# All weight splits on VectorE, and a ring of seven raw-weight slots in memory freed from the descriptor area

### Which function is being tuned?

```python
for l in range(DEPTH):                                   # DEPTH 2, D_MODEL 1024, SEQ 1024
    sh1, sc1, g1, sh2, sc2, g2 = jnp.split(c_act @ ada_w[l] + ada_b[l], 6, axis=-1)
    h = _modulate(_rmsnorm(x, norm_mix[l]), sh1, sc1)
    if l < N_A_LAYERS:
        y = _hgrn2_mixer(h, hg_w_in[l], hg_w_out[l], hg_g_norm[l], lbs[l])
    else:
        y = _swa_sink_mixer(h, k_band, v_band, sw_w_q[b], sw_b_q[b], sw_w_o[b], sw_sinks[b])
    x = x + g1[:, None, :] * y
    h = _modulate(_rmsnorm(x, norm_mlp[l]), sh2, sc2)
    x = x + g2[:, None, :] * (jnp.square(jax.nn.relu(h @ mlp_w1[l])) @ mlp_w2[l])   # 1024 -> 4096 -> 1024
    if l == N_A_LAYERS - 1:
        k_band, v_band = _shared_kv(x, c_act, kv_ada_w, kv_ada_b, kv_norm, kv_w, kv_b)
return _rmsnorm(x, final_norm)
```

### Which lines change?

GpSimd's loop over `POOL_UNITS` goes, and so do VectorE's skip of these units and its wait for them. VectorE splits units 29 to 36 in its own order: after each `both` of the tiles 8 to 15 it calls `lo_upto` for the unit five ahead. The ring of raw slots has seven places instead of four. Their 12 KB in each partition come from the area for the descriptors of GpSimd's loads, set to 4,096 bytes.

```diff
-RAW, SPLIT = 4, 5
+RAW, SPLIT = 7, 5
...
-POOL_UNITS = (PARTS["g"] + SPLIT, PARTS["out"] + SPLIT)
...
-                for u in range(*POOL_UNITS):
-                    eng.wait_ge(hi_done, u + 1)
-                    eng.wait_ge(lo_done, u)
-                    eng.tensor_tensor(w_lo[:, u % SPLIT, :], raw_place(u), w_hi[:, u % SPLIT, :].bitcast(f32),
-                                      ALU.subtract).then_inc(lo_done, 1)
-
...
-                    if v == POOL_UNITS[0]:
-                        nxt[0] = POOL_UNITS[1]
-                        continue
-                    if v == POOL_UNITS[1]:
-                        eng.wait_ge(lo_done, v)
...
             for i in range(HEADS, HEADS + GATES_FIRST):
                 both(i, qg[:, i, :])
+                lo_upto(PARTS["q"] + i + SPLIT)
...
                     t = HEADS + GATES_FIRST + GATES_LATE.index(i)
                     both(t, qg[:, t, :])
+                    lo_upto(PARTS["q"] + t + SPLIT)
...
-    nc = bacc.Bacc("TRN2", target_bir_lowering=False, num_devices=1)
+    nc = bacc.Bacc("TRN2", target_bir_lowering=False, num_devices=1, dynamic_dma_scratch_size=4096)
```

### What does the profiler show before the change?

The page is one execution under the profiler, slowest core; times in us unless marked ns, Lnnn a source line. Parts: engine busy times, 40 slices in busy tenths (PEclk is TensorE's granted clock), DMA queues, the critical chain, the costliest instruction groups (busy, mean ns, idle before and its releaser), DMA issues.

```text
span 829.2 us, 9592 instructions; the slowest of 8 cores (822.2 to 829.2 us)
## 1 busy us (share of the span) xinstructions
PE 695.3 (84%) x3520; PEld 587.2 (71%) x3520; DVE 584.0 (70%) x906; ACT 405.7 (49%) x602; POOL 87.4 (11%) x124
## 2 busy tenths in 40 slices
PE   4199789999979979787967999999959576988793
PEld 1088467888657769776867999999948464765572
DVE  1995466665677574699559799888777837678683
ACT  4652661133442147722356566645446544766580
POOL 0001002212112220242000000011100310000000
PEclk9578778888989978977979999999979688999998
DMA  8974066788576876431016377799953856678820
GB/s 269 337 227 140 0 203 220 241 267 257 176 234 209 260 253 227 128 126 52 2 38 204 122 230 229 245 291 339 325 199 116 285 208 204 228 269 267 274 103 25
DMA packets 45486, 166.50 MB, mean 201 GB/s; under 512 B 4944, under 2 KB 5072, under 8 KB 45440
## 3 DMA queue, kind: packets, MB, share of 16 engines
q1 hardware_dynamic: 31280, 114.24, 41.9%
q0 software_dynamic: 14160, 51.65, 19.6%
HBM read 165.35 MB, written 0.52 MB: 200 GB/s over the span
## 4 chain that ended last, share of the span: by engine, by line
PE 39%; issue 20%; DVE 17%; DMA 16%; ACT 5%; POOL 1%; SPq 0%; DVEq 0%; ACTq 0%; POOLq 0%
PE bank L1280 38%; DMA ada_raw<-in_ada 8%; DMA raw<-in_weights 6%; DVE ada_raw L866 4%; DVE w_lo L859 3%; DVE e_b L1003 2%; DMA x_all<-in_xT 2%; ACT w_hi L513 1%; POOL p_b L492 1%; DVE s_o L1025 1%; DVE a_own L1037 0%; DVE e_b L1021 0%; DVE xn L1118 0%; PE bank L1553 0%; SPq L422 0%
## 5 line engine op out<-in xcount | busy, mean ns | idle before, releaser
L1280 PE MATMUL bank<-w_hi,h 128*128 128x512 f32 x640 | 220.7, 429 | 28.7 <-DVE h L396 13.7
L859 DVE TENSOR_TENSOR w_lo<-raw,w_hi 128x1024 fp32r<-128x1024 f32 x168 | 203.4, 1221 | 58.2 <-ACT w_hi L513 56.7
L513 ACT ACTIVATE w_hi<-raw 128x1024 fp32r<-128x1024 f32 x176 | 185.0, 1058 | 93.2 <-DMA raw<-in_weights 83.2
L1280 PEld LDWEIGHTS bank<-w_hi,h 128*128 128x128 f32 x640 | 131.4, 210 | 63.8 <-issue 21.3
L866 DVE CUSTOM_DVE_ANT_0 ada_raw<-ada_raw,cact 128x1024 f32<-128x1024 f32 x99 | 119.3, 1222 | 62.6 <-DMA ada_raw<-in_ada 62.1
L1280 PE MATMUL bank<-w_lo,h 128*128 128x512 f32 x320 | 135.1, 422 | 0.0
L476 POOL DMA_DIRECT2D ada_raw<-in_ada x96 | 51.0, 531 | 473.1 <-DVE ada_sum L866 473.1
L1280 PE MATMUL bank<-hl,w_hi 128*128 128x384 f32 x288 | 89.1, 379 | 9.2 <-DVE hl L1114 9.2
L1280 PEld LDWEIGHTS bank<-w_lo,h 128*128 128x128 f32 x320 | 66.8, 209 | 14.6
L1280 PE MATMUL bank<-hl,w_lo 128*128 128x192 f32 x288 | 74.4, 258 | 0.0
L1280 PE MATMUL bank<-hid,w_hi 128*128 128x384 f32 x256 | 73.0, 359 | 0.4 <-DVE w_lo L859 0.4
(11 more groups left out here) (235 smaller groups left out, 1036.3 us busy)
## 6 DMA issues: line engine op xcount, KB each, us to landing
raw<-in_weights SPq DMA_DIRECT2D x176, 512.0 KB, 5.0
ada_raw<-in_ada POOLq DMA_DIRECT2D x96, 512.0 KB, 5.2
x_all<-in_xT SPq DMA_DIRECT2D x8, 512.0 KB, 9.6
ada_h<-in_ada SPq DMA_DIRECT2D x8, 512.0 KB, 17.7
raw_h<-in_weights SPq DMA_DIRECT2D x1, 2560.0 KB, 12.7
ada_raw<-in_ada SPq DMA_DIRECT2D x3, 512.0 KB, 18.9
ada_raw<-in_weights SPq DMA_DIRECT2D x1, 1536.0 KB, 16.8
ada_z<-in_ada SPq DMA_DIRECT2D x2, 512.0 KB, 18.9
```

The costliest lines, as they stand in the source:

```text
L513: eng.activation(w_hi[:, v % SPLIT, :], raw_place(v), ACT.Copy).then_inc(hi_done, 1)
L859: eng.tensor_tensor(w_lo[:, v % SPLIT, :], raw_place(v), w_hi[:, v % SPLIT, :].bitcast(f32), ALU.subtract).then_inc(lo_done, 1)
L1280: return eng.matmul(o, a, b, start=start, stop=stop, skip_group_check=loose)
```

### How long did it take before?

| | |
|---|---|
| median of 3 runs | 832.48 us (828.56 to 835.22) |
| span of the profiled execution, slowest core (3) | 829.2 us |
| spans of the 8 cores | 822.2 to 829.2 us |
| TensorE (matmul) busy | 695.3 us, 84% |
| VectorE busy | 584.0 us, 70% |
| ScalarE busy | 405.7 us, 49% |
| GpSimd busy | 87.4 us, 11% |
| memory traffic | 166.50 MB, mean 201 GB/s |

### Did it help?

Faster: a run takes 4.2% less time than it did.

The changed kernel takes 797.85 us (median of 4 runs, 796.29 to 799.12), against 831.18 for the kernel before (median of 4, 828.56 to 835.22): ratio 0.958 (0.954 to 0.962), 33 us or 4.2% less. The forecast was 806, in a range of 795 to 820.

What follows compares the result with a forecast made beforehand. No single engine bounds it: VectorE sets the pace at 341 to 390, memory and almost TensorE at 560 to 608. Core 3: 829.2 - 7 - 4.7 - 2.4 - 12.2 = 802.9, with 3.3 outside 806 us, range 795 to 820.

Steps and rivals of the forecast that it cites:

- GpSimd's splits: Gate stage: moving eight splits to VectorE ends 17.1 us of stalls, costs 9.8 and a 0.5 wait; gain 7 us.
- w2: End of w2: deeper ring brings data earlier, so VectorE's last sum runs at 604.8 instead of 609.5; gain 4.7 us.
- The second norm: Last layer's second norm: earlier loads free ScalarE sooner, removing VectorE's idle wait; gain 2.4 us (1 to 2.55).
- m1 and m2: Last MLP: seven slots end waits for raw data; 8.8 us in m1 plus 3.4 in m2, 12.2 on core 3.
- costs an ada tile perhaps 3 us, but at 240 gives as much back: Units leaving beside ada loads at 273 cost perhaps 3 us, one unit instead of four at 240 returns it; net nothing.
- the area, priced at nothing: Smaller descriptor area for GpSimd's loads: bounds were nothing or loads held back; taken as nothing.
- Only half works: Rival: splits gain 0 through exposed waits, ring gives 5.7 us and 1 in w2; 825 us, chance 0.10.
- the three cases called faster: The forecast (0.52) and the first two rivals (0.20, 0.13), together given 0.87 for faster by over 1%.
- All cores at the lower clock in m1 and m2: Rival: clock 0.81 on every core there, gain 1.8 us instead of 12.2 on core 3; 816.6 us, chance 0.20.
- The forecast for core 1: Core 1 at clock 0.81 in m1 and m2 gains 7 us there, none in m2; span 822.2 to 801.1.
- Memory doesn't give more: Rival: 277 GB/s is the limit in m1 and m2, ring gives 5.7 us there, 2 in w2; 815 us, chance 0.13.
- The descriptor area holds GpSimd back: Rival: two ada loads in flight instead of three from 177 to 303, 53 us slower; 859 us, chance 0.05.

Runs made afterwards that it cites:

- e1: The kernel before with only GpSimd's descriptor area cut to 4,096 bytes; 823.78 us, ratio 0.996.
- e2: The kernel before with only the eight splits moved from GpSimd to VectorE, ring of four and default area kept; 818.84 us, ratio 0.991.
- e6: e5 plus eight GpSimd subtractions of two SBUF operands, used by nobody, where its splits stood; 810.73 us, ratio 0.972.
- e7: e6 with copies of one SBUF operand in place of the subtractions; no total time given, gate stage 39.8 to 40.7 us.
- e3: The kernel before with only the ring of seven and the 4,096-byte area, GpSimd keeping its splits; 798.48 us, ratio 0.967.
- e4: The changed kernel with SyncE's loads of units 21 and 22 held to the ring-of-four condition; 788.76 us, ratio 0.954.
- e9: The changed kernel run again with no edit, on a third chip; 801.84 us, ratio 0.966.
- e8: e5 with four ada slots instead of three, so six raw and four ada slots; 795.32 us.
- e10: e8 run again without an edit, on a third chip; 798.05 us.
- e12: e8 run a third time, on a fourth chip; 778.76 us, ratio 0.934 to the kernel before.
- e11: e10 with five raw and five ada slots instead of six and four; 795.15 us.
- e5: e4 with six raw slots instead of seven, the two units still held; 805.02 us, ratio 0.959.

### Why the prediction held, and where it didn't

**GpSimd's splits: right, 7 us forecast, 9.0 up to the last gate product and 7 to 8 in all.** The next instruction starts 1.13 us after a split, not 1.22, and only one wait of 0.59 is exposed. And the stage as measured ends ahead of the eighth split, which VectorE makes behind the last gate product. After, core 5:

```profile
379.65 0.36 DVE L979 TENSOR_TENSOR qg<-bank,t_b 128x192 f32<-128x192 f32 x1
379.93 1.22 DVE L847 TENSOR_TENSOR w_lo<-raw,w_hi 128x1024 fp32r<-128x1024 f32 x1
```

So the stage gives 17.1 - 7 x 1.13 - 0.6 = 8.6, and a wait of 0.47 us that the kernel before had in it (at 359.51) is gone: 9.1, against 9.0 measured. With the eighth split it is 7.5 to 8, and up to the first sum of the next stage 6.7 us came out between e1 and e2, 8.3 between before and after (88.0 and 79.7). e2 shows the gain alone, e6 and e7 bring the stall back with operations nobody waits for. The Trainium skill, SBUF — State Buffer (SBUF: two separate sides), calls the port pair that the two engines share an exclusive lock, held for the whole instruction, for which a VectorE operation with two SBUF inputs competes with a GpSimd operation that reads SBUF; e6 and e7 agree, with 2.11 us and 1.25 us for an instruction of 0.42.

**w2: 4.2 us in the mean of the cores where I said 4.7, right in size; on core 3 itself 2.1.** The order behind it is as foreseen. On core 3 the last sum of w2 now follows the last split ahead of it at once, with 0.55 us of waiting where 1.30 stood in the earlier trace rows:

```profile
594.60 1.23 DVE L847 TENSOR_TENSOR w_lo<-raw,w_hi 128x1024 fp32r<-128x1024 f32 x1 [0.55 <-ACT w_hi L506]
595.74 0.35 DVE L979 TENSOR_TENSOR y_b<-bank,t_b 128x192 f32<-128x192 f32 x1
```

But it stands 4.5 us behind TensorE's last weight load of w2, where the forecast had 1.2 (603.6 to 604.8) and the kernel before 5.9. The data had not come 4.7 us earlier: core 3 took data at 328 GB/s there, at a DMA share of 1.00, so the spare rate on which the forecast counted was not there. Weight loads (count, ns, first and last start) and a window:

```profile
L1270 PEld LDWEIGHTS bank<-hid,w_lo x256: 190/191/191, 518.6 to 591.2; 128*128 128x128 f32 x128
```
```profile
545.00:596.00 51.00, 48.90 (x342) 48.60 (x341) 39.27 (x52) 24.65 (x32) 4.30 (x9) 1.00 1.00 328
```

In the mean of the cores this lag went from 6.1 to 3.0 us, in e3 to 1.6.

**The second norm: 2.0 on core 3 where I said 2.4**; 0.53 us of the wait of 2.55 is left.

**m1 and m2: right in mechanism, the terms too small.** I set squares at 6.4 apart and m2 at 45.5. Core 5, the slowest, has just 6.39 and 44.6; core 3 has 6.2 and 43.6. So 15.4 instead of 12.2 on core 3, and 15.9 between e1 and e3. The stated floor of m2, 32 x 1.41 = 45.1, was itself too high: m2 has 192 matmuls, and 43.6/192 is 0.227 us for one, not 0.235. The 0.235 was busy time over recorded matmuls, and not all are recorded (186 of these 192). ScalarE still waits 14.8 us for raw data where I said under 10, which costs nothing in m1, where TensorE is busy throughout.

**The step that failed: "costs an ada tile perhaps 3 us, but at 240 gives as much back".** The cost was there and hardly anything came back: the ada stretch lost 4.7 us in the mean, and the start up to the last forget-gate product is 236.9 us in e3 and 237.7 in e1, less apart than the cores of one run. I had seen that SyncE is released at 273, counted two units ready, and priced it as one delay of 3 us. It was three units, and 7 us for the tile on the path (12.46 against 5.4), in a stretch whose chain is 66% landings of ada tiles. e4 takes it away.

**A second one: the area, priced at nothing.** Its bounds were no cost and a cost; that it could gain was not asked, because the end of the trace was not read. Between the issue of the output and the end of the span lay 6.9 us, of which the transfer needed 2.7. The DRAIN that fills it, in all 8 cores of each profile:

| kernels | area | ada slots | GpSimd's DRAIN, us | last sum to end, us |
|---|---|---|---|---|
| before, e2 | default | 3 | 8.69 | 13.0 |
| after, e1, e3 to e7, e9 | 4,096 | 3 | 2.32 | 9.1 to 9.4 |
| e8, e10, e12 | 4,096 | 4 | 1.91 | 9.1 to 9.4 |
| e11 | 4,096 | 5 | 1.83 | 9.1 to 9.4 |

That the size of the area changes it is shown (e1 changes nothing else). What GpSimd does in it is not, nor why more ada slots shorten it. No size between the two was run; once the DRAIN ends before the output lands, a shorter one brings nothing more (9.1 to 9.4 us with 2.32 as with 1.83).

**The sum** came out 8 us high. On core 3 the difference of -37.8 us is -26.3 forecast, +4.2 for the ada stretch, -2.0, -3.2 and -3.9 for the gate stage, the last MLP and the end, +3.0 for w2 and the norm, and -9.6 in stretches with no term (the clock at the start and the last row of the table). Core 5 got to 795.2 with a start 6.2 us later than before, not earlier. That the sum comes as near as 1% is in part luck: a loss of 4 to 5 us and a gain of 3.9, neither foreseen, nearly cancel.

Three smaller slips of the prediction change nothing in its forecast. The high end of 9 for the splits asks more than splits at 1.14 give (17.1 - 9.1 = 8.0). *Only half works* adds up to 6.7 and not 7.7, so to 822.5 and 826 us. The chances of the three cases called faster add up to 0.85, not 0.87.

**The rivals.** *All cores at the lower clock in m1 and m2* did not come: in this profile no core had it there. Nor is it a property of the kernel: it belongs to the execution. In the profile before, cores 0, 1, 4 and 5 had 0.81 there; e1, with the same order of work, none; and of e8, e10 and e12, which are one kernel, e10 alone had it there throughout, on cores 0 and 1. These show the rival's price too: with six slots, squares 6.8 apart and 52.4 us for m2, where 7.1 and 51 were stated. Elsewhere it struck cores 0, 1, 4 and 5 from 176 to 339 in e5. Cores 1 and 2 in e5 (columns as in the earlier trace rows), and cores 0 and 6 in e8:

```profile
220.00:340.00 120.00, 116.76 (x517) 98.48 (x516) 73.21 (x115) 54.67 (x88) 19.08 (x35) 0.81 0.70 223
...
220.00:340.00 120.00, 106.78 (x546) 90.08 (x546) 77.36 (x129) 58.33 (x93) 18.11 (x33) 0.94 0.70 225
```
```profile
440.00:540.00 100.00, 100.00 (x703) 100.00 (x702) 89.94 (x149) 58.60 (x100) 5.30 (x10) 1.00 0.85 269
...
440.00:540.00 100.00, 100.00 (x607) 100.00 (x607) 80.27 (x137) 53.74 (x94) 4.26 (x8) 0.81 0.71 227
```

In e9 cores 4 to 7 had 0.81 from 51 to 212 us but for short dips below it, in e11 from 396 to 559 and from 655 to 784. The whole die of which the Trainium skill, TensorE: Matmul & The Clock Gate (Part 1, the peak-current limiter), speaks was seen at it for over 100 us in two of the 14 profiles (in e12 for some 50), pairs of neighbouring cores beside others at full clock in seven (before, e3, e5, e6, e7, e8, e10). The forecast for core 1 (801.1; it took 779.6) took the clock of one execution for a trait of that core.

*Memory doesn't give more* fell with 326 GB/s at a share of 1.00. *Only half works* fell with e2 and e3. *The descriptor area holds GpSimd back* fell with e1, where the area alone makes the kernel faster.

### What carries over to other kernels?

When a ring is made deeper, look for every place where the issuing queue is held by something else: all that the new slots let through leaves at once when it is released, and if another stream's landings are on the path there, they get longer and the path with them. Read the last 10 us of a span as closely as the stages; a closing instruction that no busy row shows can be the longest wait in it. And when memory for slots is freed, ask which ring bounds which stage before giving it all to one: here six weight slots and four ada slots (with the two units held) take 0.934 of the time before, seven and three 0.958.

### What did the hardware show that I had not expected?

- GpSimd's closing DRAIN depends on the size of its descriptor area: 8.69 us by default, 2.32 at 4,096 bytes (1.83 with five ada slots), and it can outlast the output's transfer by 4 us.
- A copy of one operand on GpSimd holds up VectorE as well, for 0.8 us on average where the copy alone takes 1.1.
- With up to seven loads of 512 KB open, a unit lands 7.8 us after its issue (median) instead of 5.0, and an ada tile 5.4 instead of 5.2. From the profile's list of issues, after:

```profile
raw<-in_weights SPq DMA_DIRECT2D x176, 512.0 KB, 7.8
ada_raw<-in_ada POOLq DMA_DIRECT2D x96, 512.0 KB, 5.4
```

- A granted clock of 0.81 comes and goes between executions of the same program, on pairs of neighbouring cores or on four of a die. Its long stretches lasted 128 to 164 us each.
